# Twenty-four row slots for an expert retrieval: eight of them lent by the weight ring, handed out in fours

### Which function is being tuned?

```python
def peer_ffn(h, w_query, sub_keys, expert_u, expert_v):
    t = h.reshape(T, D)                                   # T = 256, D = 1024
    q = (t @ w_query).reshape(T, PEER_HEADS, 2, PEER_HALF)
    s = jnp.einsum('thpd,pnd->thpn', q, sub_keys)
    top_s, top_i = lax.top_k(s, PEER_TOPK)                # 8 heads, 16 best of 128 keys, twice
    cand_s = (top_s[:, :, 0, :, None] + top_s[:, :, 1, None, :]).reshape(T, PEER_HEADS, 256)
    cand_i = (top_i[:, :, 0, :, None] * N_KEYS + top_i[:, :, 1, None, :]).reshape(T, PEER_HEADS, 256)
    best_s, best_pos = lax.top_k(cand_s, PEER_TOPK)
    experts = jnp.take_along_axis(cand_i, best_pos, axis=-1).reshape(T, 128)
    gates = jax.nn.softmax(best_s, axis=-1).reshape(T, 128)
    ...
    # for each block of 128 tokens
    act = jax.nn.gelu(jnp.einsum('td,ted->te', tb, expert_u[eb]), approximate=False)
    return jnp.einsum('te,ted->td', gb * act, expert_v[eb])
```

### What does the change do?

There are 24 slots: the 16 of `big`, and eight in the first two pieces of the ring, four each. Up to the last 32 rows of a layer the rows go round 24 slots; the last 32 go round the 16 own ones. The waits of GpSimd come every four rows in place of eight, and each is computed from the row that was last in the slot. SyncE waits, before the first weight piece of a layer, until the lent slots are free: GpSimd counts up once ahead of the layers and once after the last row of each. The diagonal matrices go round twelve places as before. The diff:

```diff
 PICKS = PH * TOPK
-ROWS = 16
-HALF = ROWS // 2
+SLOTS_OWN, SLOTS_LENT = 16, 8
+ROWS = SLOTS_OWN + SLOTS_LENT
+BATCH = 4
 NEG = -1.0e30
...
-        expert = [big[:, (j + ROWS // 2) % ROWS * D:((j + ROWS // 2) % ROWS + 1) * D] for j in range(ROWS)]
+        expert = [big[:, (j + 4) % SLOTS_OWN * D:((j + 4) % SLOTS_OWN + 1) * D] for j in range(SLOTS_OWN)]
+        expert += [ring[:, j // 4, j % 4 * D:(j % 4 + 1) * D] for j in range(SLOTS_LENT)]
         diag = hT[:, 0:3, :].rearrange("p a (b n) -> p (a b) n", n=P)
...
         scratch_free = sem("scratch_free")
+        lent_free = sem("lent_free")
         vectors_in, consts_in, x_in, bmod_in, wide_in = sem("vectors_in"), sem("consts_in"), sem("x_in"), sem("bmod_in"), sem("wide_in")
...
-        VROWS = [j for j in range(ROWS) if j % 4 == 3]
-        PROWS = [j for j in range(ROWS) if j % 4 != 3]
-        NV, NP, RUN = len(VROWS), len(PROWS), PICKS // ROWS
         STAGES = [(t, c) for t in range(LAT) for c in range(4)]
         NSTAGE, SPAN = len(STAGES), PICKS // 4
-        RUNS = SPAN // ROWS
-        BATCHES = 2 * SPAN // HALF
+        TOTAL, NP = 2 * LAT * PICKS, 12
+        LENT_UNTIL = TOTAL - 2 * SLOTS_OWN
+        slot_of = [g % ROWS if g < LENT_UNTIL else (g - LENT_UNTIL) % SLOTS_OWN for g in range(TOTAL)]
+        uses_of = [slot_of.count(s) for s in range(ROWS)]
+        nth_use = [slot_of[:g + 1].count(slot_of[g]) for g in range(TOTAL)]
+        by_pe = [g // SPAN % 2 == 1 and g % 4 != 3 for g in range(TOTAL)]
+        freed_p = [sum(by_pe[:g + 1]) for g in range(TOTAL)]
+        freed_v = [g + 1 - freed_p[g] for g in range(TOTAL)]
+        def row_number(stage, value, r):
+            return (2 * stage + value) * SPAN + r
+        def row_before(g):
+            return max((o for o in range(g) if slot_of[o] == slot_of[g]), default=None)
...
                "small_in": 6 * 16, "gain_in": 16,
-               "free_v": LAT * (PICKS + NV * RUN), "free_p": LAT * NP * RUN,
-               "diag_ready": LAT * NP * RUN}
+               "free_v": freed_v[-1], "free_p": freed_p[-1], "diag_ready": freed_p[-1]}
         S = {f: sem(f) for f in PER}
-        PER |= SECOND | {"layer_done": 1, "row_in": 16 * RUN * 2 * LAT}
+        PER |= SECOND | {"layer_done": 1}
+        PER |= {f"row_in{s}": 16 * uses_of[s] for s in range(ROWS)}
         PER |= {f"landed{s}": 16 * len(range(s, CHUNKS_B, SLOTS)) for s in range(SLOTS)}
...
-        def rows_freed(batch):
-            stage, n = divmod(batch, BATCHES)
-            u, w = min(n + 1, BATCHES // 2), max(0, n + 1 - BATCHES // 2)
-            by_dve = stage * (SPAN + NV * RUNS) + u * HALF + w * NV // 2
-            by_pe = stage * NP * RUNS + w * NP // 2
-            return by_dve, by_pe
...
                     sp.nop(nofuse=True)
+                    if c == 0:
+                        sp.wait_ge(lent_free, l + 1)
+                        sp.nop(nofuse=True)
                     if c == SEARCH_SLOT:
...
+            pool.drain().then_inc(lent_free, 1)
             with pool.Fori(0, LAYERS) as l:
...
                 tables = [A[name].rearrange("l e n -> (l e) n") for name in ("expert_u_2", "expert_v_2")]
+                seen_v = seen_p = 0
                 for stage, (t, c) in enumerate(STAGES):
...
                     pool.nop(nofuse=True)
-                    for n in range(BATCHES):
-                        batch = stage * BATCHES + n
-                        v, n = divmod(n, BATCHES // 2)
-                        if batch == 1:
-                            pool.wait_ge(emptied["sc"], me.at(8, "sc"))
-                            pool.nop(nofuse=True)
-                        if batch >= 2:
-                            by_dve, by_pe = rows_freed(batch - 2)
-                            pool.wait_ge(S["free_v"], me.at(by_dve, "free_v"))
-                            pool.nop(nofuse=True)
-                            if by_pe:
-                                pool.wait_ge(S["free_p"], me.at(by_pe, "free_p"))
+                    for value in range(2):
+                        for r in range(SPAN):
+                            g = row_number(stage, value, r)
+                            if g == SLOTS_OWN - 4:
+                                pool.wait_ge(emptied["sc"], me.at(8, "sc"))
                                 pool.nop(nofuse=True)
-                        for j in range(HALF):
-                            k = c * SPAN + n * HALF + j
-                            s = k % ROWS
+                            if r % BATCH == 0 and row_before(g) is not None:
+                                last = max(row_before(h) for h in range(g, g + BATCH))
+                                if freed_v[last] > seen_v:
+                                    seen_v = freed_v[last]
+                                    pool.wait_ge(S["free_v"], me.at(seen_v, "free_v"))
+                                    pool.nop(nofuse=True)
+                                if freed_p[last] > seen_p:
+                                    seen_p = freed_p[last]
+                                    pool.wait_ge(S["free_p"], me.at(seen_p, "free_p"))
+                                    pool.nop(nofuse=True)
+                            k = c * SPAN + r
                             pool.indirect_dma_start(
-                                out=expert[s], out_offset=None, in_=tables[v],
+                                out=expert[slot_of[g]], out_offset=None, in_=tables[value],
                                 in_offset=bass.IndirectOffsetOnAxis(ap=picks[:, t, k:k + 1], axis=0),
-                            ).then_inc(row_in[s], 16)
+                            ).then_inc(row_in[slot_of[g]], 16)
+                pool.drain().then_inc(lent_free, 1)
             pool.wait_ge(layer_done, 1 + LAYERS)
...
                     for c in range(4):
-                        for run in range(RUNS):
-                            turn = (t * 4 + c) * RUNS + run
-                            for n, j in enumerate(PROWS):
-                                pe.wait_ge(row_in[j], me.at(16 * (turn // RUNS * 2 * RUNS + RUNS + run + 1), "row_in"))
-                                pe.wait_ge(S["diag_ready"], me.at(turn * NP + n + 1, "diag_ready"))
-                                for half in range(2):
-                                    last = nc.tensor.matmul(outs[half][:, :], diag[:, n, :],
-                                                            expert[j][:, half * CH:(half + 1) * CH],
-                                                            start=False, stop=False, skip_group_check=True)
-                                last.then_inc(S["free_p"], 1)
+                        for r in range(SPAN):
+                            g = row_number(4 * t + c, 1, r)
+                            if not by_pe[g]:
+                                continue
+                            pe.wait_ge(row_in[slot_of[g]], me.at(16 * nth_use[g], f"row_in{slot_of[g]}"))
+                            pe.wait_ge(S["diag_ready"], me.at(freed_p[g], "diag_ready"))
+                            for half in range(2):
+                                last = nc.tensor.matmul(outs[half][:, :], diag[:, (freed_p[g] - 1) % NP, :],
+                                                        expert[slot_of[g]][:, half * CH:(half + 1) * CH],
+                                                        start=False, stop=False, skip_group_check=True)
+                            last.then_inc(S["free_p"], 1)
                     pe.wait_ge(S["acc_ready"], me.at(t + 1, "acc_ready"))
...
                     act.wait_ge(S["weighed"], me.at(stage + 1, "weighed"))
-                    for run in range(RUNS):
-                        turn = stage * RUNS + run
-                        for n, j in enumerate(PROWS):
-                            if turn:
-                                act.wait_ge(S["free_p"], me.at((turn - 1) * NP + n + 1, "free_p"))
-                            k = c * SPAN + run * ROWS + j
-                            nc.scalar.activation(diag[:, n, :], eye[:, :], ACT.Copy,
-                                                 scale=dots[:, t, k:k + 1]).then_inc(S["diag_ready"], 1)
+                    for r in range(SPAN):
+                        g = row_number(stage, 1, r)
+                        if not by_pe[g]:
+                            continue
+                        n = freed_p[g]
+                        if n > NP:
+                            act.wait_ge(S["free_p"], me.at(n - NP, "free_p"))
+                        nc.scalar.activation(diag[:, (n - 1) % NP, :], eye[:, :], ACT.Copy,
+                                             scale=dots[:, t, c * SPAN + r:c * SPAN + r + 1]).then_inc(S["diag_ready"], 1)
...
                     for r in range(SPAN):
-                        j = r % ROWS
-                        dve.wait_ge(row_in[j], me.at(16 * (stage * 2 * RUNS + r // ROWS + 1), "row_in"))
-                        v.tensor_tensor_reduce(out=junk[j % 2], in0=expert[j], in1=ttok[:, t, :], scale=1.0,
```

(22 more changed lines are left out.)

### What does the profiler show before the change?

One profiled execution on the slowest core, in us unless ns is written; L12 is line 12 of the kernel. 1 busy time (PEld: TensorE's weight loads), 2 busy tenths in 40 slices (PEclk: granted clock), 3 DMA queues, 4 the chain that ended last, 5 costly groups with the idle time before them and its releaser, 6 DMA issues.

```text
span 3383.9 us, 30582 instructions
## 1 busy us (share of the span) xinstructions
PE 2367.8 (70%) x9831; PEld 1541.1 (46%) x9831; DVE 1768.1 (52%) x3782; ACT 702.8 (21%) x1328; POOL 1118.7 (33%) x1103
## 2 busy tenths in 40 slices
PE   6997999989799899833455533389985554333555
PEld 3454778875598677621222211156765222111222
DVE  2343657663376221467565677522126656776654
ACT  1241334332233143110011110112601111100111
POOL 2000000000000000056666666730004666666675
PEclk9998999989799899966777766789998777667777
DMA  8251675632143522489999899953235999999997
GB/s 250 83 192 50 255 292 215 203 137 100 50 175 125 192 100 77 147 304 353 342 346 336 325 333 342 391 191 103 97 124 192 348 330 332 333 351 347 344 333 284
DMA packets 263140, 797.54 MB, mean 236 GB/s; under 512 B 20793, under 2 KB 23065, under 8 KB 262976
## 3 DMA queue, kind: packets, MB, share of 16 engines
q0 software_dynamic: 151264, 542.69, 43.9%
q1 hardware_dynamic: 110736, 250.62, 20.5%
q10 hardware_dynamic: 976, 2.22, 0.2%
HBM read 793.60 MB, written 1.84 MB: 235 GB/s over the span
## 4 chain that ended last, share of the span: by engine, by line
PE 56%; DVE 22%; POOL 7%; issue 7%; DMA 5%; DVEq 2%; ACT 1%; ACTq 0%; POOLq 0%
PE bank L585 24%; PE bank L1031 10%; PE bank L813 8%; POOL big L524 7%; DVE hT L1816 7%; PE bank L830 7%; DVE xn L1816 7%; DMA big<-in_expert_u,picks 2%; DVEq L1311 1%; DMA big<-in_expert_v,picks 1%; PE bank L605 1%; PE bank L726 1%; DMA ring<-in_w_ff 1%; DVE ring L1759 1%; DVE xn L1338 1%
## 5 line engine op out<-in xcount | busy, mean ns | idle before, releaser
L1031 PE MATMUL bank<-big,hT 128*128 128x512 f32 x1536 | 697.7, 617 | 857.4 <-ACT hT L1300 857.4
L1031 PEld LDWEIGHTS bank<-big,hT 128*128 128x128 f32 x1536 | 303.6, 199 | 1251.5 <-ACT hT L1300 878.9
L524 POOL DMA_INDIRECT big<-in_expert_u,picks x512 | 543.7, 1062 | 832.6 <-DVE picks L1803 617.4
L524 POOL DMA_INDIRECT big<-in_expert_v,picks x512 | 532.3, 1040 | 315.5 <-issue 147.6
L1848 DVE SCALAR_TENSOR_TENSOR xn<-big,dots,xn 128x1024 f32<-128x1024 f32 x128 | 165.2, 1290 | 486.1 <-DMA big<-in_expert_v,picks 481.6
L585 PE MATMUL bank<-hT,ring 128*128 128x256 f32 x1792 | 406.3, 385 | 6.9 <-ACT hT L1209 3.1
L585 PEld LDWEIGHTS bank<-hT,ring 128*128 128x128 f32 x1792 | 341.1, 193 | 54.1 <-issue 8.5
L1816 DVE CUSTOM_DVE_ANT_0 xn<-big,gate 128x1024 f32<-128x1024 f32 x256 | 313.8, 1226 | 83.9 <-DMA big<-in_expert_u,picks 53.9
L1816 DVE CUSTOM_DVE_ANT_0 hT<-big,gate 128x1024 f32<-128x1024 f32 x256 | 313.1, 1223 | 22.6 <-DMA big<-in_expert_u,picks 15.8
L1581 DVE TENSOR_TENSOR w_lo<-ring,w_hi 128x1024 fp32r<-128x1024 f32 x192 | 233.7, 1222 | 147.2 <-ACT w_hi L1201 145.9
L585 PE MATMUL bank<-ring,hT 128*128 128x512 f32 (+1 forms) x736 | 294.7, 560 | 8.0 <-DVE hT L1395 4.4
(11 more groups left out here) (257 smaller groups left out, 2710.2 us busy)
## 6 DMA issues: line engine op xcount, KB each, us to landing
ring<-in_w_ff SPq DMA_DIRECT2D x48, 2048.0 KB, 7.6
ring<-in_w_in SPq DMA_DIRECT2D x26, 2048.0 KB, 8.9
ring<-in_w_mod SPq DMA_DIRECT2D x24, 2048.0 KB, 11.6
ring<-in_w_out SPq DMA_DIRECT2D x8, 2048.0 KB, 7.7
ring<-in_w_query SPq DMA_DIRECT2D x8, 2048.0 KB, 11.3
big<-in_expert_u,picks POOLq DMA_INDIRECT x512, 6.3
big<-in_expert_v,picks POOLq DMA_INDIRECT x512, 6.2
ring<-in_w_diff_o SPq DMA_DIRECT2D x2, 2048.0 KB, 7.5
```

The lines of the kernel that those rows point to most:

```text
L524: pool.indirect_dma_start(out=expert[s], out_offset=None, in_=tables[v], in_offset=bass.IndirectOffsetOnAxis(ap=picks[:, t, k:k + 1], axis=0),
L1031: last = nc.tensor.matmul(outs[half][:, :], diag[:, n, :], expert[j][:, half * CH:(half + 1) * CH], start=False, stop=False, skip_group_ch ...
```

### How long did it take before?

| what | before |
| --- | --- |
| time, median of 3 | 3376.49 us |
| the profiled execution's own time | 3385.86 us |
| its span in the trace | 3383.9 us |
| mean granted TensorE clock | 0.848 |
| busy: TensorE / VectorE / GpSimd / ScalarE | 70% / 52% / 33% / 21% |
| queue of the gathers (q0) | 542.69 MB, 43.9% of 16 engines' span |
| queue of the weights (q1) | 250.62 MB, 20.5% |
| chain that ended last, by engine | PE 56%, DVE 22%, POOL 7%, issue 7%, DMA 5% |
| u rows issued (first to last, two layers) | 1422.2 to 3309.9 us |
| v rows issued | 1487.4 to 3354.8 us |

### Faster or slower?

Change in run time: -6.3%.

The time went from 3377.94 to 3162.33 us (medians of four runs each; 3376.47 to 3379.47 and 3159.53 to 3176.41). The ratio is 0.937, with a 95% interval of 0.9342 to 0.9398. The profiled execution took 3163.18 us, its span is 3160.9 us. I forecast 3236 us, 3200 to 3300: faster, but 74 us too little.

What follows compares the result with a forecast made beforehand. With 24 slots the prediction took the transfers to bound a retrieval stage at 84 us, 88 us with slack. The sum was 3376 - 150 (shorter stages) + 10 (moved loads, last rows) = 3236 us, range 3200 to 3300 us.

Steps and rivals of the forecast that it cites:

- What the time was lost to: Expert retrieval: a stage of 98.7 us is a cycle in which GpSimd's v rows wait until TensorE has emptied slots.
- The strongest rival: Retrieval: transfers already hold the gathers at 0.91, slots bring nothing, late weights stall TensorE; some 3390 us; slower had 0.03.
- first term: Retrieval stage: 88 us in place of 98.7, saving 10.7 us in seven steady steps of two layers, 150 us.
- the slots' own cycle: Retrieval stage by slots alone: a v half of 25 us and a u half of 53 us, 78 us.
- second term: Ring loads after the last rows, later first load and last 32 rows on 16 slots: a cost of 10 us.
- the floor: Retrieval stage: transfers set the pace, 33.55 MB at 400 GB/s, 84 us.

### Why was the prediction wrong?

**What the time was lost to: right.** The forecast, 3236 us, said that a stage of the retrieval was a cycle through too few slots: the u half, then a v half in which GpSimd could not ask for v rows until TensorE had emptied slots. The main cause of the measured 215.6 us is this: with 24 slots in fours a stage takes 83.8 us in place of 98.7, 14.9 us in each of fourteen steps of two layers, 209 us (the traces have 216.0 us for the fourteen, of which some 10 us belong to the weight loads below), and it comes from the v half (45.1 to 31.5 us in the chain), while the u half stays (52.6 and 52.8 us). GpSimd's waits for a slot fell from 196.6 us to 15.5 us. Two kernels with a part of the change each show the shares. Twenty-four slots in the old batches of eight gave a stage of 89.0 us and 3208.14 us in all; the old sixteen slots in fours gave 94.0 us and 3291.82 us. So depth is the larger part, 9.7 us a stage against 4.7 us, and they nearly add up to the 14.9.

**The strongest rival: fell.** It said that the gathers were already held by the transfers at a DMA share of 0.91 and 336 GB/s, with a time near 3390 us. They went to 1.02 and 402 GB/s.

**The failed step, first term: 88 us for a stage.** The forecast worked out a floor of 84 us from a stretch of 30 us of the kernel before without a wait, at 400 GB/s, and then added 4 us of slack without a reason from the trace. There is no slack: a stage takes 83.8 us. That is (88 - 83.8) x 14 = 59 us too little saved. The forecast had put the slots' own cycle at 78 us. That it is short enough shows in the waits, 46 of 0.34 us each; its size was not measured, and sums of the same kind gave a stage of 83 us for 24 slots in eights and 91 us for 16 slots in fours, where 89.0 and 94.0 us were measured.

**The failed step, second term: 10 us against for the moved weight loads, the later first load and the last rows on 16 slots.** The forecast counted them as a cost. They are a gain. With sixteen slots in eights, and only the rest of the change, the kernel took 3357.23 us, 0.9956 of before (0.9931 to 0.9981), 21 us less. By the traces three things make that up, of which no run has one alone:

- The weight loads: about 14 us of gain. In the kernel before, four pieces (8 MB) of the next layer's weights were fetched among the gathers of the first retrieval, not two as the forecast said; at 400 GB/s they are 21 us of transfers. In that kernel the first retrieval was 20.6 us shorter and the second, which has no layer after it, 6.3 us; the difference is put down to the loads. The late loads do not lie under TensorE's last half stage, as the forecast had it: in the changed kernel they start at 2122.05 us, 3.3 us before the last matmul of the sum (2125.31). They cost nothing there, as the piece from that matmul to the first row of the second retrieval is 317.2 us before and after.
- The start of each retrieval: 6.3 us of gain, twice, for which the forecast had no term. The diff also moves a wait of GpSimd, for the scores of the search: twelve rows go out ahead of it in place of eight, and four issues of 1.25 us are 5.0 us. In the whole change the stretch from the first row to the first v half shrank from 83.0 and 78.6 to 72.1 us.
- The later first load: a cost that is real but small. The first layer's first weights now wait behind GpSimd's own small loads, and its projections start 25.7 us after the last matmul of the block before in place of 18.3 us, 7.3 us later.

Lines of the changed kernel's chain where those projections start:

```profile
1084.94 19.76 PE bank L844 x87
...
1112.35 6.19 POOLq L494
...
1118.75 11.56 DMA ring<-in_w_in
1130.31 0.04 issue
1130.36 9.85 PE bank L599 x34
```

GpSimd's queue (POOLq) comes first, then the transfer of 2 MB, and only then the projections. The last rows on 16 slots cost little: from TensorE's start on the last v half to the end of the run the second retrieval took 65.5 us, before 64.5. Net, the term should have been about 20 us of gain, a swing of some 30 us. The two misses together are 89 us, against 83 us between the spans of the two profiled executions (223.0 us saved, 140 forecast) and 74 us between the medians. The spans show more than the medians mostly because the profiled execution of the kernel before was 7.9 us slower than its median.

**The reason behind the floor: probably wrong, its number right.** I said that the transfers set the pace at 84 us. The runs point to GpSimd's issue. In the changed kernel nothing keeps it waiting but the 0.30 us between issues, and 64 x (1.00 + 0.31) us is 83.8 us: the 402 GB/s are 512 KB for each 1.31 us. In the stretch that gave the floor GpSimd's issues followed one another in the same way, so its 400 GB/s were not a limit of the transfers alone, and 100 us of the changed kernel ran at 409 GB/s. Issues with nothing on VectorE took 0.943 us at a DMA share of 1.02 and 0.951 us at 0.67, so the fuller transfers did not hold them up. With half the bytes per row the stage did not fall but rose to 88.4 us, as the issues rose to 1.08 us; with dots and accumulations of half the width it stayed at 83.8 us. Nor did rows land later in the changed kernel than before (a median of 6.3 us against 6.2), as they would behind transfers that fall back. What stays open is how close the transfers' own limit is, as the DMA share is 1.02 to 1.03, and why half rows lengthen the issues.

### What carries over to other kernels?

When a gather's buffers go round a pipeline, write down the cycle from the chain: how long until a slot is free, then the issues, the landing, the consumer. Slots that shorten it are worth it until the cycle is below the floor of the issuing engine or of the transfers. Once it is clearly below, take the floor itself, without slack; a sum that comes out at the floor is no proof, as 24 slots in eights had a sum of 83 us and took 89.0. Release slots in pieces as small as the consumer frees them, and count prefetches that share the DMA engines with a critical gather as its cost: here fetching them later gained about 14 us. Read the diff for every wait that moves; one that the forecast had not counted was worth 6.3 us a layer.

### What did the runs show of the hardware?

An indirect DMA's issue on GpSimd has a floor of 0.94 us with 0.30 us between, and VectorE lengthens it. In the changed kernel, of 382 issues between 1500 and 2000 us (matched in time with VectorE's instructions), 43 with nothing on VectorE took 0.943 us on average, 160 beside dots alone 1.03 us, and single ones went to 1.85 us. With half rows, one that began inside an accumulation of 1.28 us took 1.99 us, and halving the width of VectorE's instructions took the issues beside an accumulation alone from 1.46 to 1.10 us on average. Those that began inside an accumulation took 1.47 us, those into which one began 0.97 us. The Trainium skill, page "SBUF — State Buffer", section "Who interferes with whom", says that a VectorE instruction with two inputs in SBUF contends with a GpSimd instruction that reads SBUF, and that the shared port pair is an exclusive lock. The lengthened issues agree with it, if the issue reads its row numbers from SBUF, which no run shows. The run with narrow work and whole rows (mean issue still 1.00 us) shows that the length of VectorE's instructions alone does not give the mean.

Random rows of 4 KB were gathered on this one core at 401 GB/s over 500 us, and at 409 GB/s over 100 us. The Trainium skill, same page, section "A bandwidth-pool intuition that's wrong (but worth ruling out)", gives about 358 GB/s for HBM to one core, worked out as half of what a stack gives to two cores. With one core at work the measurement is above that share and decides; with more cores no run here shows it.
